# Routing stage of a mixture of experts: its VectorE chain rewritten

**Profiler page.** How to read it: one execution, slowest core, us unless ns; L and a number is a source line. 1 busy time by engine, 2 the same in 40 slices (tenths; PEclk the granted TensorE clock), 3 DMA queues, 4 the chain that set the end, 5 groups by cost and what they waited for, 6 DMA issues and landing times. The chain is left out here.

```text
span 2919.8 us, 31394 instructions
## 1 busy us (share of the span) xinstructions
PE 2669.5 (91%) x11890; PEld 2072.3 (71%) x11890; DVE 1879.7 (64%) x2550; ACT 1538.8 (53%) x1705; POOL 180.9 (6%) x158
## 2 busy tenths in 40 slices
PE   6999979993999999988989998698957999999998
PEld 5888868882888888876855443354846888888877
DVE  4112233536888988966443888764447899898964
ACT  4212120222788788765233555454316878878764
POOL 0000000001011111110000000100001111111100
PEclk9999999995999999998989999799978999999999
DMA  3222253215999999975011000001137999999851
GB/s 142 105 80 105 79 202 101 87 58 220 372 385 384 382 381 384 372 297 210 21 41 58 1 29 0 10 1 45 55 132 288 384 377 379 385 386 389 331 219 51
DMA packets 129828, 578.86 MB, mean 198 GB/s; under 512 B 29072, under 2 KB 33296, under 8 KB 75024
## 3 DMA queue, kind: packets, MB, share of 16 engines
q1 hardware_dynamic: 108080, 534.88, 48.1%
q0 software_dynamic: 19296, 33.60, 3.1%
q10 hardware_dynamic: 2304, 8.39, 0.7%
HBM read 549.52 MB, written 63.96 MB: 210 GB/s over the span
## 5 line engine op out<-in xcount | busy, mean ns | idle before, releaser
L1435 DVE TENSOR_TENSOR exp_w_lo<-experts_raw,exp_w_hi 128x2048 fp32r<-128x2048 f32 x400 | 909.3, 2289 | 148.8 <-ACT exp_w_hi L1432 140.1
L1432 ACT CAST exp_w_hi<-experts_raw 128x2048 fp32r<-128x2048 f32 x400 | 763.5, 1913 | 183.1 <-PE exp_ph L355 88.5
L353 PE MATMUL exp_ph<-exp_w_hi,exp_xT_hi 128*128 128x512 f32 x1200 | 477.2, 398 | 5.7 <-DVE exp_xT_lo L1423 5.5
L355 PE MATMUL exp_ph<-exp_w_hi,exp_xT_lo 128*128 128x512 f32 x1200 | 470.7, 392 | 0.0
L354 PE MATMUL exp_ph<-exp_w_lo,exp_xT_hi 128*128 128x512 f32 x1200 | 469.4, 391 | 0.0
L353 PE MATMUL exp_py<-exp_w_hi,exp_small 128*128 128x512 f32 x672 | 273.8, 407 | 16.2 <-DVE exp_small L1429 8.3
L355 PE MATMUL exp_py<-exp_w_hi,exp_small 128*128 128x512 f32 x672 | 266.4, 396 | 0.0
L354 PE MATMUL exp_py<-exp_w_lo,exp_small 128*128 128x512 f32 x672 | 265.9, 396 | 0.0
L353 PEld LDWEIGHTS exp_ph<-exp_w_hi,exp_xT_hi 128*128 128x128 f32 x1200 | 227.5, 190 | 52.6 <-DVE exp_xT_lo L1423 6.7
L355 PEld LDWEIGHTS exp_ph<-exp_w_hi,exp_xT_lo 128*128 128x128 f32 x1200 | 226.5, 189 | 49.0
L354 PEld LDWEIGHTS exp_ph<-exp_w_lo,exp_xT_hi 128*128 128x128 f32 x1200 | 227.0, 189 | 45.7
(11 more groups left out here) (342 smaller groups left out, 3910.0 us busy)
## 6 DMA issues: line engine op xcount, KB each, us to landing
experts_raw<-in_moe_w SPq DMA_DIRECT2D x400, 1024.0 KB, 7.8
gm_in_chunks<-in_a_w_in SPq DMA_DIRECT2D x8, 2048.0 KB, 8.6
gmlp_rows<-gin_act_out SPq DMA_DIRECT2D x64, 256.0 KB, 2.0
gout_v<-gmlp_rows SPq DMA_DIRECT2D x16, 512.0 KB, 5.0
gout_u<-gmlp_rows SPq DMA_DIRECT2D x16, 512.0 KB, 4.0
gout_raw<-in_a_w_out SPq DMA_DIRECT2D x16, 512.0 KB, 8.2
experts_raw<-in_ple_w_gate SPq DMA_DIRECT2D x8, 1024.0 KB, 7.0
at_in_chunks<-in_b_w_in SPq DMA_DIRECT2D x4, 2048.0 KB, 9.6
```

What stands on the lines that cost most here:

```text
L353: nc.tensor.matmul(out, x[0], w[0], start=first, stop=False)
L355: return nc.tensor.matmul(out, x[1], w[0], start=False, stop=last)
L1432: return nc.scalar.copy(w_hi[:, slot], raw[:, source])
L1435: return nc.vector.tensor_tensor(w_lo[:, slot], raw[:, source], w_hi[:, slot].bitcast(F32), ALU.subtract)
```

**Old kernel.**

| what | before |
|---|---|
| time, median of 3 (range) | 2916.83 us (2916.32 to 2919.4) |
| profiled execution, its time | 2921.6 us |
| its span in the profile | 2919.8 us |
| mean granted TensorE clock | 0.956 |
| busy, share of the span: PE, DVE, ACT, POOL | 91%, 64%, 53%, 6% |
| routing stage, layer 0, first VectorE step to last | 666.11 to 698.11 us |
| routing stage, layer 1, first VectorE step to last | 2159.58 to 2191.64 us |

**Task.**

```python
def hier_moe(h, w_group, b_group, w_expert, b_expert, w1, w3, w2):
    ...
    g_logits = (xs @ w_group).astype(jnp.float32) + b_group
    g_sel = jnp.argmax(g_logits, axis=-1)
    p_group = jnp.take_along_axis(jax.nn.softmax(g_logits, axis=-1), g_sel[:, None], axis=1)[:, 0]
    e_logits = ((xs @ w_expert).astype(jnp.float32) + b_expert).reshape(T, N_EXPERT_GROUPS, EXPERTS_PER_GROUP)
    local = jnp.take_along_axis(e_logits, g_sel[:, None, None], axis=1)[:, 0]
    top_p, top_i = lax.top_k(jax.nn.softmax(local, axis=-1), EXPERT_TOP_K)
    gates = p_group[:, None] * top_p / jnp.sum(top_p, axis=-1, keepdims=True)
    e_flat = (g_sel[:, None] * EXPERTS_PER_GROUP + top_i).reshape(-1)
    ...
    counts = jnp.bincount(e_flat, length=N_EXPERTS)
    padded = (counts + MOE_BLOCK - 1) // MOE_BLOCK * MOE_BLOCK
    padded_end = jnp.cumsum(padded)
    padded_start = padded_end - padded
    start = jnp.cumsum(counts) - counts
    dest = padded_start[e_sorted] + jnp.arange(A) - start[e_sorted]
    ...
    y = buf_y[dest] * g_sorted[:, None].astype(buf_y.dtype)
```

**Patch.**

- The bias addition is the stage's first VectorE step; the constants that depend on no input come after the experts' choice. `ones` and `before` are made on GpSimd.
- The four additions of the group mask are one.
- TensorE computes the counts ahead of the ranks and signals each; VectorE works on the counts when they are there.
- The running sum over 32 experts is one scan in place of a copy and five doubling steps of two instructions; copies and casts are folded into neighbouring steps.
- The terms of a pair's place are fused; both choices are multiplied and reduced in one instruction each.
- The last addition of the table writes the integers directly.
- The gates' last four steps are in the experts' stage, ahead of VectorE's first split.

```diff
--- before.py
+++ after.py
@@ -814,15 +814,17 @@
         lg = sb("lg", [P, NT, NL])
         upto = sb("upto", [P, P])
         before = sb("before", [P, P], BF16)
+        steps, from_last = sb("steps", [P, NE]), sb("from_last", [P, NE])
         ones = sb("ones", [P, P], BF16)
         f4a, f4b = sb("f4a", [P, NT, NG]), sb("f4b", [P, NT, NG])
-        gm, pg, se = sb("gm", [P, NT]), sb("pg", [P, NT]), sb("se", [P, NT])
-        m1, m2, r1, r2 = (sb(n, [P, NT]) for n in ("m1", "m2", "r1", "r2"))
+        gm, se = sb("gm", [P, NT]), sb("se", [P, NT])
+        m1, m2, r2 = (sb(n, [P, NT]) for n in ("m1", "m2", "r2"))
         el, fe = sb("el", [P, NT, NE]), sb("fe", [P, NT, NE])
-        one1, one2 = sb("one1", [P, NT, NE]), sb("one2", [P, NT, NE])
+        chosen = sb("chosen", [P, 2, NT, NE])
+        one1, one2 = (chosen[:, c] for c in range(2))
         both = sb("both", [P, NT, NE], BF16)
         rank, q, over = sb("rank", [P, NT, NE]), sb("q", [P, NT, NE]), sb("over", [P, NT, NE])
-        cnt, ov, c1, c2, c3 = (sb(n, [P, NE]) for n in ("cnt", "ov", "c1", "c2", "c3"))
+        cnt, ov, a, c3 = (sb(n, [P, NE]) for n in ("cnt", "ov", "a", "c3"))
         dest = sb("dest", [P, NT, 2])
         dest_i, at_i = sb("dest_i", [P, 2 * NT], I32), sb("at_i", [P, 2, 2 * NT], I32)
         at = sb("at", [P, 2, 2 * NT])
@@ -841,7 +843,7 @@
         pc = ps("pc", [P, NE])
         ptab = ps("ptab", [P, 2, NBC])
         upto_in, numbers_in, chain, exp_in, exp_out = (sem(n) for n in ("upto_in", "numbers_in", "chain", "exp_in", "exp_out"))
-        both_ready, ranked, placed, pair_ready, tabled = (sem(n) for n in ("both_ready", "ranked", "placed", "pair_ready", "tabled"))
+        both_ready, ranked, placed, pair_ready, tabled, before_ready = (sem(n) for n in ("both_ready", "ranked", "placed", "pair_ready", "tabled", "before_ready"))
         flat = lambda a: a.rearrange("p t e -> p (t e)")
 
         def over_tiles(row, n):
@@ -862,16 +864,21 @@
 
                 nc.gpsimd.iota(pair[:].rearrange("p (t c) -> p t c", c=2), [[2 * P, NT], [1, 2]], base=0, channel_multiplier=2).then_inc(pair_ready, 1)
                 nc.gpsimd.iota(count_i[:], [[1, P]], base=0, channel_multiplier=0).then_inc(pair_ready, 1)
+                nc.gpsimd.memset(ones[:], 1.0).then_inc(before_ready, 1)
+                pool.wait_ge(upto_in, 16)
+                nc.gpsimd.tensor_tensor(before[:], upto[:], core.ident[:], ALU.subtract).then_inc(before_ready, 1)
 
             @block.tensor
             def _(pe):
+                pe.wait_ge(before_ready, 2)
                 pe.wait_ge(both_ready, 1)
+                for t in range(NT):
+                    last = nc.tensor.matmul(pc[:], ones[:], both[:, t], start=t == 0, stop=t == NT - 1)
+                last.then_inc(ranked, 1)
                 for t in range(NT):
                     for i in range(t):
                         nc.tensor.matmul(pr[:, t], ones[:], both[:, i], start=i == 0, stop=False)
                     last = nc.tensor.matmul(pr[:, t], before[:], both[:, t], start=t == 0, stop=True)
-                for t in range(NT):
-                    last = nc.tensor.matmul(pc[:], ones[:], both[:, t], start=t == 0, stop=t == NT - 1)
                 last.then_inc(ranked, 1)
 
                 pe.wait_ge(placed, 1)
@@ -884,7 +891,7 @@
                 act.wait_ge(exp_in, 1)
                 nc.scalar.activation(f4b[:], f4a[:], ACT.Exp).then_inc(exp_out, 1)
                 act.wait_ge(exp_in, 2)
-                nc.scalar.activation(r1[:], m2[:], ACT.Exp).then_inc(exp_out, 1)
+                nc.scalar.activation(gates[:, :, 1], m2[:], ACT.Exp).then_inc(exp_out, 1)
 
             @block.vector
             def _(dve):
@@ -896,89 +903,67 @@
                     dve.wait_ge(chain, links[0])
 
                 v = nc.vector
-                link(v.memset(ones[:], 1.0))
-
+                link(v.tensor_tensor(lg[:], logits[:], over_tiles(bias[:], NL), ALU.add))
+
+                link(v.tensor_reduce(gm[:], lg[:, :, 0:NG], AX.X, ALU.max))
+                link(v.tensor_tensor(f4a[:], lg[:, :, 0:NG], each(gm[:], NG), ALU.subtract))
+                dve.sem_inc(exp_in, 1)
+                link(v.tensor_tensor(fe[:, :, 0:NG], lg[:, :, 0:NG], each(gm[:], NG), ALU.is_equal))
+                link(v.tensor_tensor(fe[:, :, 0:NG], fe[:, :, 0:NG], over_tiles(crow[:, C_GDESC:C_GDESC + NG], NG), ALU.mult))
+                link(v.tensor_reduce(r2[:], fe[:, :, 0:NG], AX.X, ALU.max))
+
+                link(v.tensor_tensor(fe[:, :, 0:NG], over_tiles(crow[:, C_GDESC:C_GDESC + NG], NG), each(r2[:], NG), ALU.is_equal))
+                link(v.tensor_scalar(over[:, :, 0:NG], fe[:, :, 0:NG], -1.0, -NEG, ALU.add, ALU.mult))
+                by_group = lambda x: x.rearrange("p t (g e) -> p t g e", g=NG)
+                link(v.tensor_tensor(by_group(el[:]), by_group(lg[:, :, NG:NL]), over[:, :, 0:NG].unsqueeze(3).to_broadcast([P, NT, NG, EPG]), ALU.add))
+                dve.wait_ge(exp_out, 1)
+                link(v.tensor_reduce(se[:], f4b[:], AX.X, ALU.add))
+                link(v.reciprocal(gates[:, :, 0], se[:]))
+
+                def first_greatest(one, top):
...
+                first_greatest(one1, m1[:])
+                link(v.scalar_tensor_tensor(flat(el[:]), flat(one1), 2 * NEG, flat(el[:]), ALU.mult, ALU.add))
+                first_greatest(one2, m2[:])
+
+                link(v.tensor_tensor(m2[:], m2[:], m1[:], ALU.subtract))
+                dve.sem_inc(exp_in, 1)
+                link(v.tensor_tensor(both[:], one1, one2, ALU.add))
+                dve.sem_inc(both_ready, 1)
+
+                v.memset(steps[:], 1.0)
+                v.tensor_scalar(from_last[:], crow[:, C_EIDX:C_EIDX + NE], -1.0, float(NE - 1), ALU.mult, ALU.add)
                 dve.wait_ge(pair_ready, 2)
                 v.tensor_copy(count[:], count_i[:])
                 link(v.tensor_scalar(part_i[:, 1], pair[:], 15, None, ALU.bitwise_and))
                 link(v.tensor_scalar(part_i[:, 0], pair[:], 4, None, ALU.logical_shift_right))
                 link(v.tensor_copy(part[:], part_i[:]))
                 link(v.tensor_scalar(part[:, 0], part[:, 0], 16.0, -float(NO_ROW), ALU.mult, ALU.add))
-                dve.wait_ge(upto_in, 16)
-
-                link(v.tensor_tensor(before[:], upto[:], core.ident[:], ALU.subtract))
-                link(v.tensor_tensor(lg[:], logits[:], over_tiles(bias[:], NL), ALU.add))
-
-                link(v.tensor_reduce(gm[:], lg[:, :, 0:NG], AX.X, ALU.max))
...
-                for g in range(NG):
-                    link(v.tensor_tensor(el[:, :, g * EPG:(g + 1) * EPG], lg[:, :, NG + g * EPG:NG + (g + 1) * EPG], over[:, :, g:g + 1].to_broadcast([P, NT, EPG]), ALU.add))
-                dve.wait_ge(exp_out, 1)
-                link(v.tensor_reduce(se[:], f4b[:], AX.X, ALU.add))
-                link(v.reciprocal(pg[:], se[:]))
-
-                def first_greatest(one, top):
...
-                first_greatest(one1[:], m1[:])
-                link(v.scalar_tensor_tensor(flat(el[:]), flat(one1[:]), 2 * NEG, flat(el[:]), ALU.mult, ALU.add))
-                first_greatest(one2[:], m2[:])
-
-                link(v.tensor_tensor(m2[:], m2[:], m1[:], ALU.subtract))
-                dve.sem_inc(exp_in, 1)
-                link(v.tensor_tensor(both[:], one1[:], one2[:], ALU.add))
-                dve.sem_inc(both_ready, 1)
-                dve.wait_ge(exp_out, 2)
-                link(v.tensor_scalar(r2[:], r1[:], 1.0, None, ALU.add))
-                link(v.reciprocal(r2[:], r2[:]))
-                link(v.tensor_tensor(gates[:, :, 0], r2[:], pg[:], ALU.mult))
-                link(v.tensor_tensor(gates[:, :, 1], gates[:, :, 0], r1[:], ALU.mult))
 
                 dve.wait_ge(ranked, 1)
-                link(v.tensor_copy(rank[:], pr[:]))
-                link(v.tensor_copy(cnt[:], pc[:]))
-                link(v.tensor_copy(whole_i[:], rank[:]))
+                link(v.tensor_scalar(cnt_i[:], pc[:], float(P - 1), float(P), ALU.add, ALU.max))
+                link(v.tensor_scalar(cnt_i[:], cnt_i[:], P.bit_length() - 1, None, ALU.logical_shift_right))
+                link(v.tensor_scalar(ov[:], cnt_i[:], -1.0, None, ALU.add))
+                link(v.tensor_tensor_scan(a[:], steps[:], ov[:], 0.0, ALU.mult, ALU.add))
+                link(v.tensor_tensor(c3[:], a[:], ov[:], ALU.subtract))
+                link(v.tensor_tensor(c3[:], c3[:], from_last[:], ALU.add))
+
+                dve.wait_ge(ranked, 2)
+                v.scalar_tensor_tensor(rank[:], pr[:], 64.0, over_tiles(crow[:, C_EIDX:C_EIDX + NE], NE), ALU.mult, ALU.add)
+                link(v.tensor_copy(whole_i[:], pr[:]))
                 link(v.tensor_scalar(whole_i[:], whole_i[:], P.bit_length() - 1, None, ALU.logical_shift_right))
                 link(v.tensor_copy(q[:], whole_i[:]))
-
-                link(v.tensor_scalar(cnt[:], cnt[:], float(P - 1), float(P), ALU.add, ALU.max))
-                link(v.tensor_copy(cnt_i[:], cnt[:]))
```

(61 more changed lines are left out.)

**Outcome.** Change in run time: +0.57%.

The changed kernel takes 2935.31 us (median of 6 runs, 2933.8 to 2937.08), the kernel before, in the same runs, 2917.69 us (median of 6): the ratio is 1.0057, 95% interval 1.0046 to 1.0067. It became 17.6 us slower. The profiled execution has a span of 2932.0 us (before 2919.8: the spans are 12.2 us apart, not 17.6, as the one before was longer than its median and this one shorter) and a mean granted TensorE clock of 0.954 (before 0.956).

The account below looks back on a forecast made before the run. The prediction took routing to be bound by a serial VectorE chain and the experts' stage by full TensorE and DMA. Front, group mask, chain and smaller terms summed to 7.6 us per layer, 15.3 in all: 2901.5 us, range 2896.5 to 2906.5.

Parts of the forecast that it names:

- The chain loses 7.6 us per layer: Routing stage, serial VectorE steps: the summed savings were put at 7.6 us per layer, 15.3 us in all.
- the front: Start of the routing stage: the bias addition comes first instead of waiting behind constants, saving 2.16 us per layer.
- the 0.2 for the earlier count: Routing stage: with constants moved into waiting time, the first count may start some 0.2 us sooner per layer.
- The scan over 32 elements: Routing stage, running sum: taken for a small step; at 1 us it would cost 1.6 us in all.
- The group mask: Routing stage: four additions, 1.00 us, become one of 0.46 us with its hand-over, saving 0.57 us per layer.
- The gates' four steps hide in VectorE's idle time ahead of its first split: Start of the experts' stage: some 0.85 us of small steps fit into VectorE's 1.71 us of idle time.
- The experts' stage is full on TensorE and DMA, so it passes the shift on to the end, and keeps its own length: Experts' stage, TensorE busy 509.28 of 510 us, DMA share 0.98: the end loses what the chain loses, twice.
- The strongest way to end slower is a lower granted clock in the experts' stage: After the shorter pause, 3% on 510 us, 15 us per layer, near 2932 us; chance of ending slower 0.01.

**Why the prediction was wrong.**

The prediction was 2901.5 us; measured were 2935.3. Its steps, one by one:

- *The chain loses 7.6 us per layer.* Right. From the first DMA issue of the routing stage to the first cast of the experts' stage it was 33.0 us before (666.00 to 699.01) and is 25.3 after (665.53 to 690.80): 7.7 us, and 7.8 in layer 1 (2159.48 to 2192.55, and 2165.26 to 2190.57). Of the terms, the front (the addition of the bias no longer behind constants) gave its 2.2 us. From the sum of both choices to the cast of the destinations the chain took 12.2 us before (677.26 to 689.45) and takes 7.2 now (674.25 to 681.44), 5.0 us saved where 4.7 had been reckoned, counting the 0.2 for the earlier count. (The reckoning had a slip in it: 10.19 less 5.5 is 4.7, and it put 4.5.) The scan over 32 elements took 0.23 us, a small step as assumed. The group mask (one addition for four) gave about 0.3 of its 0.6 us, because the step ahead of it took 0.43 us in place of 0.18.
- *The gates' four steps hide in VectorE's idle time ahead of its first split.* They did hide, but their size was wrong: 1.65 us together in place of 0.85 (690.93 to 692.58), as the first of them took 1.00 us, and of the 1.71 us of idle time 0.23 was left.
- *The experts' stage is full on TensorE and DMA, so it passes the shift on to the end, and keeps its own length.* This step failed. The shift was passed on, but the stage did not keep its length: 11.7 and 11.5 us longer in the two layers up to the end of the loop over blocks, and another 7.7 behind it. The diff's new tile of 32 bytes in that stage was given no term. It was read as unchanged because its work is; what changed in it is the place of its operands.
- *The strongest way to end slower is a lower granted clock in the experts' stage.* That isn't what happened: the granted clock in 510 us of the stage was 1.00 before and after. The size it had been given, 15 us per layer, lies near what was lost (33 us in all against the kernel with the tile moved) by luck, with another cause.

The main cause of the measured outcome is the new 32-byte tile `share`. It was allocated ahead of the stationary operands and behind the moving ones, so that their distance became 288 in place of 256 bytes modulo 512, and the three-pass products of the experts' stage came 0.233 us after one another in place of 0.227 (over all of them 0.2331 in place of 0.2277). In the traces the shorter chain gave back 15.5 us in the two layers, and the experts' stages with the gated input embeddings behind them took 30.9 us more. With that tile allocated last, and nothing else altered, the changed kernel took 2901.99 us (ratio 0.9947 to the kernel before, 0.9931 to 0.9964), 33 us less than with it in the middle. That this is within 0.5 us of the prediction is in part luck: the kernel before took 2919.88 us in that series, so the gain was 17.9 us and not 15.3, and in the traces 4.4 us of it is a shorter experts' stage in layer 0 (649.75 us against 654.17), which the shorter chain doesn't account for. With 32 unused bytes at that place and nothing else, the kernel before went from 2919.88 to 2947.04 us. With weights and x moved together by 32 bytes it stayed at 2917.74 us. Some 6 us stay unexplained: the same 32 bytes cost 27 us under the old chain and 33 under the new one; the traces show the excess in the experts' stage of layer 0 (7.8 us and 16.1), not in layer 1 (13.5 and 11.7).

**What to carry to other kernels.**

A new tile is a change to every tile allocated behind it. Put a small new tile last, or check that the stationary and moving operands of a matmul-bound stage keep their distance (here, 0 was quick and so was what the tiles' sizes give as 256 bytes), before judging an edit by its time. When a stage whose work did not change gets slower at an unchanged clock and without new waits, compare the interval between two equal instructions, and test by adding nothing but unused bytes.

The second gMLP stage of this kernel runs at 0.233 us with its operands 96 bytes apart; whether moving them would gain there wasn't tried.

**What the runs showed of the hardware.**

**The issue interval of 128x512 fp32r products depends on where the operands lie against each other.** It was 0.227 us at distances of 0 and 256 bytes modulo 512, and 0.233 us at 96 and 288, all at granted clock 1.00 (the distances worked out from the tiles' sizes). Moving the stationary operands by 32 bytes took the kernel before from 2919.88 to 2947.04 us; moving the weights with them left it at 2917.74. The Trainium skill, page "SBUF — State Buffer", section "SBUF: two separate sides", says that TensorE never waits for another user of this memory, and lists an independent second read port for loading the stationary operand. The traces agree as far as other engines go: in the slow kernel the interval was 0.2335 us even where ScalarE, VectorE and GpSimd did nothing. They don't bear out that the two reads are independent in time, as the place of one operand against the other cost 2.4 to 3% of the rate; which access gives way to which, no run here shows.

**A GpSimd instruction held some VectorE steps up.** In the timeline of the kernel after, two VectorE steps (TENSOR_SCALAR) that start just behind a GpSimd step end with it:

```profile
667.47 0.45 POOL L869 TENSOR_TENSOR route_before<-route_upto,ident 128x128 bf16<-128x128 f32 x1 [1.33 <-DMA route_upto<-in_const_mat]
667.52 0.43 DVE L916 TENSOR_SCALAR route_over<-route_fe 128x32 f32<-128x32 f32 x1
...
690.91 1.91 POOL L1477 MEMSET exp_xg<- 128x1024 f32 x2 [22.99 <-POOLq L105]
690.93 1.00 DVE L1641 TENSOR_SCALAR exp_share<-gates 128x8 f32<-128x8 f32 x1
```

The first VectorE step took 0.18 us in the kernel before, and the second has 8 elements, for which such a step took 0.17 us there. Both started just after GpSimd's, and ended as GpSimd's subtraction (667.92) and the first of its two memsets, about 0.95 us each, ended. Not every step is held: the three small ones that follow, beside the second memset, took 0.20, 0.17 and 0.17 us. The Trainium skill, page "SBUF — State Buffer", section "SBUF: two separate sides", says that VectorE, in a mode that uses two ports, and GpSimd share a pair of ports, an "exclusive lock, not a bandwidth split". The trace agrees with the lock, 0.43 us in place of 0.18; in which mode VectorE worked, it doesn't show. So moving constants to GpSimd gave back 0.25 us in layer 0 and 0.29 in layer 1, and the gates' step beside the memset cost 0.8 us that only idle time hid.
